# Another order around attention: prompt results normed as rows, first weights and hidden chunks fetched and split earlier

## The edit

- **Start.** The gate half of the first weight block is loaded ahead of the pooling weights, with a semaphore of its own (`first_in`); ACT writes its high part after the first mixer copy and that of the up half after the last; DVE's two subtractions move likewise. The split of chunk 3 moves ahead of the loop of stage 2; the state rows move into it, to f = 6. The hidden chunks change places (first twelve in `regE`, last ten in `regD`), so the wait for the stored state moves from f = 3 to f = 12.
- **Down products.** PE counts each of the first four tiles of its last chunk as it is done with it (`u_free`); ACT and DVE split hidden chunks 0 to 3 ahead of the norm of chunk 21.
- **Projections.** The gate sums of the prompt move from i = 18 to i = 20, those of the sample to i = 21; the turn of the gates for the output moves from c = 3 to c = 6, its copies from i = 20 to i = 23.
- **Prompt attention.** `norm_p` goes. `values` has its operands exchanged, so its result is queries x 64 features; `o_rows` (DVE) norms four blocks at a time, `o_turn` (PE) turns them back, `copy_o` is one copy. The loops are one pass less deep.
- **Sample attention and w_o.** `s_copy` moves from DVE to ACT, `s_out` has two copies instead of four, the order of all queues is new, and six of the eight steps of the first `w_o` product stand ahead of the last `s_values`. SP's loads of expert pieces 8 and 1 wait for later events.

```diff
@@ sync
+            load_gu(0, 0)
             load(U_POOL, ...)
-            for b in range(BLK):
...
+            load_gu(0, 1)
+            for b in range(1, BLK):
                 for half in range(2):
+                    load_gu(b, half)
...
-            sp.wait_ge(S("pv_mm"), 2 * H)
+            sp.wait_ge(S("o_mm"), KC)
             load_piece(0, 8)
...
             load_piece(0, 0)
+            sp.wait_ge(S("wo_lo"), 3)
             load_piece(0, 1)
@@ tensor
+                        if f == FC - 1 and half == 1 and k < 4:
+                            m.then_inc(S("u_free"), 1)
...
             def probs_T(n):
-                pe.wait_ge(S("p_norm"), n + 1)
+                pe.wait_ge(S("p_exp"), n + 1)
...
             def values(n):
-                at = NP * (h % 2) + 128 * qt
+                at = 128 * qt + HD * (h % 2)
                 for t in range(qt + 1):
-                    m = mm(P[5 + c % 2][:, at:at + 128], vtok[:, t, 128 * c:128 * c + 128],
-                           PTp[:, n % 2, 128 * t:128 * t + 128], t == 0, t == qt)
+                    m = mm(P[5 + c % 2][:, at:at + HD], PTp[:, n % 2, 128 * t:128 * t + 128],
+                           vtok[:, t, HD * h:HD * h + HD], t == 0, t == qt)
+            def o_turn(c):
+                pe.wait_ge(S("o_rows"), c + 1)
+                for qt in range(2):
+                    m = pe.transpose(P[5 + c % 2][:, NP + 128 * qt:NP + 128 * qt + 128], orow[:, c % 2, qt, :], ident[:, :])
+                m.then_inc(S("o_mm"), 1)
...
-            for n in range(NA + 4):
+            for n in range(NA + 5):
                 if n < NA:
                     scores(n)
-                if n in (NA, NA + 2):
-                    s_scores((n - NA) // 2)
+                if n == NA:
+                    s_scores(0)
+                if 2 <= n < NA + 2:
+                    probs_T(n - 2)
                 if 3 <= n < NA + 3:
-                    probs_T(n - 3)
-                if n >= 4:
-                    values(n - 4)
+                    values(n - 3)
+                if n == NA + 1:
+                    s_scores(1)
+                if n >= 8 and n % 4 == 0:
+                    o_turn((n - 8) // 4)
...
             for j in range(4):
                 s_turn(j)
                 if j < 2:
+                    keys_out(2 * j)
                     s_scores(j + 2)
-                s_values(j)
+                    s_values(j)
+                    keys_out(2 * j + 1)
+                elif j == 2:
+                    s_values(2)
+                else:
+                    keys_out(4)
+                    keys_out(5)
+                    pe.wait_ge(S("wo_lo"), 1)
+                    pe.wait_ge(S("ps_exp"), 4)
+                    out_products(0, range(KC - 2))
+                    s_values(3)
@@ scalar
-                if c == 3:
-                    arrived(act, U_GU)
-                if c in (3, 5):
+                if c in (0, 7):
+                    act.wait_ge(S(f"arrived{U_GU % SLOTS}" if c else "first_in"), 16)
...
+            ffn_high(3)
...
                 act.wait_ge(S("ffn_hm"), v % FC + 1)
-                if v < 8:
+                if v < 4:
+                    act.wait_ge(S("u_free"), v + 1)
+                elif v < 8:
                     act.wait_ge(S("ffn_gu"), FC)
...
+                if f == FC - 1:
+                    for v in range(4):
+                        hid_high(v)
                 act.wait_ge(S("ffn_gn"), 2 * f + 1)
...
             s_exp(1)
+            s_copy(0)
+            keys(0)
             wo_high(0)
-            keys(0)
             s_exp(2)
             keys(1)
-            wo_high(1)
+            s_copy(1)
+            keys(2)
             o_high(0)
-            keys(2)
             s_exp(3)
             keys(3)
+            s_copy(2)
+            o_high(1)
+            wo_high(1)
+            s_copy(3)
+            keys(4)
+            o_high(2)
+            keys(5)
+            o_high(3)
             wo_high(2)
...
@@ vector
+                if f == FC - 1:
+                    for v in range(4):
+                        hid_low(v)
...
-            def norm_p(n):
...
+            def o_rows(c):
+                dve.wait_ge(S("pv_mm"), 4 * c + 4)
+                if c >= 2:
+                    dve.wait_ge(S("o_mm"), c - 1)
+                sums = 8 + 4 * (c % 2)
+                then(dve.reciprocal(stat[:, 4:8], stat[:, sums:sums + 4]))
...
+                dve.tensor_tensor(by_head(orow[:, c % 2]...), by_head(P[5 + c % 2][:, 0:NP]), ..., ALU.mult).then_inc(S("o_rows"), 1)
...
+            s_norm(0)
             s_negmax(1)
-            s_norm(0)
+            o_rows(KC - 1)
+            copy_o(KC - 1)
+            s_norm(1)
             wo_low(0)
-            for j in range(4):
...
+            s_negmax(2)
+            s_out(0)
+            o_low(0)
+            s_norm(2)
+            s_negmax(3)
+            s_out(1)
+            s_norm(3)
+            o_low(1)
+            wo_low(1)
+            s_out(2)
+            o_low(2)
+            s_out(3)
             o_low(3)
+            wo_low(2)
```

More of the change, by code:

```diff
@@ L222, in through @@
         def through(n):
-            return sum(32 if U_GU <= x < U_DN else 16 for x in range(n % SLOTS, n + 1, SLOTS))
+            return sum(32 if U_GU < x < U_DN else 16 for x in range(n % SLOTS, n + 1, SLOTS))
         def arrived(eng, n):
@@ L329, in sweeps @@
                     sums(0)
-                rows(v)
+                if v >= 4:
+                    rows(v)
                 if v == 3:
@@ L976, in s_values, with out_products @@
                 m.then_inc(S("pvs_mm"), 1)
-                if j < 3:
-                    keys_out(2 * j + 1)
             arrived(pe, U_VC)
+            def out_products(d, ks):
+                w_h, w_l = o_part(w_hi, d // 2), o_part(w_lo, d // 2)
+                for k in ks:
+                    if d == 0 and k % 2 == 0:
+                        pe.wait_ge(S("o_lo"), k // 2 + 1)
+                    h, l = (a[:, k, 128 * (d % 2):128 * (d % 2) + 128] for a in (w_h, w_l))
+                    m = products(P[d % 2][:, 0:TOK], [(h, oTh[:, k, :]), (h, oTl[:, k, :]), (l, oTh[:, k, :])],
+                                 k == 0, k == KC - 1)
+                return m
             for j in range(4):
@@ L1009, in _ @@
             for d in range(KC):
-                if d % 2 == 0:
+                if d % 2 == 0 and d:
                     pe.wait_ge(S("wo_lo"), d // 2 + 1)
@@ L1013, in _ @@
                     pe.wait_ge(S("h2"), d - 1)
-                w_h, w_l = o_part(w_hi, d // 2), o_part(w_lo, d // 2)
-                for k in range(KC):
-                    if d == 0 and k % 2 == 0:
-                        pe.wait_ge(S("o_lo"), k // 2 + 1)
-                    h, l = (a[:, k, 128 * (d % 2):128 * (d % 2) + 128] for a in (w_h, w_l))
-                    m = products(P[d % 2][:, 0:TOK], [(h, oTh[:, k, :]), (h, oTl[:, k, :]), (l, oTh[:, k, :])],
-                                 k == 0, k == KC - 1)
+                m = out_products(d, range(KC) if d else range(KC - 2, KC))
                 m.then_inc(S("wo_mm"), 1)
@@ L1324, in keys @@
                         .then_inc(S("k_tok"), 1)
-            for n in range(NA + 3):
+            for n in range(NA + 2):
+                if n >= 2:
+                    copy_pt(n - 2)
                 if n < NA:
                     p_exp(n)
-                if n == NA + 2:
-                    s_exp(0)
-                if n >= 3:
-                    copy_pt(n - 3)
+            s_exp(0)
             def wo_high(g):
@@ L1697, in v_rows, with neg_parts @@
                 dve.tensor_copy(vtok[0:NS, 2, 128 * c:128 * c + 128], b[0:NS, 256:384]).then_inc(S("v_tok"), 1)
+            zero = lambda n: ones[0:H, 0:1].to_broadcast([H, n])
+            def neg_parts(a):
+                then(dve.tensor_scalar(a[0:H, :], a[0:H, :], -1.0, None, ALU.mult))
+                then(dve.tensor_tensor(a[32:32 + H, :], a[0:H, :], upper(a[0:H, :]), ALU.subtract))
+                dve.tensor_tensor(a[64:64 + H, :], a[32:32 + H, :], upper(a[32:32 + H, :]), ALU.subtract).then_inc(S("neg_ready"), 1)
             for i in range(3 * KC):
@@ L1836, in _ @@
                 then(dve.memset(Ps[i][:, PAST + NS:640], 0.0))
-            for n in range(NA + 4):
+            for n in range(NA + 2):
                 if n < NA:
                     negmax(n)
-                if 1 <= n <= NA:
-                    norm_p(n - 1)
-                if n == NA + 1:
+                if n == NA:
                     s_negmax(0)
-                if n >= 4 and (n - 4) % 4 == 3:
-                    copy_o((n - 4) // 4)
+                if n >= 9 and n % 4 == 1:
+                    copy_o((n - 9) // 4)
+                if n >= 7 and n % 4 == 3:
+                    o_rows((n - 7) // 4)
+            s_norm(0)
             s_negmax(1)
-            s_norm(0)
+            o_rows(KC - 1)
+            copy_o(KC - 1)
             def wo_low(g):
```

131 lines of the change are left out of this document (54 added, 77 removed).

## The computation

```python
s = jnp.einsum('bqhd,bkhd->bhqk', q, k).astype(jnp.float32) * (HEAD_DIM ** -0.5)
s = s + c_q[...] - c_k[...]                    # cumulated log forget gates
s = jnp.where(k_pos <= q_pos, s, -jnp.inf)
p = jax.nn.softmax(s, axis=-1).astype(v.dtype)
return jnp.einsum('bhqk,bkhd->bqhd', p, v)
```

## The kernel as it stood

| | |
|---|---|
| Median of 3 runs | 1265.63 us (1265.49 to 1266.49) |
| Profiled execution | 1261.93 us, of which the span from first to last instruction 1260.3 us |
| PE busy | 1207.9 us, 96% of the span |
| DVE busy | 986.2 us, 78% |
| ACT busy | 785.2 us, 62% |
| Granted TensorE clock, mean | 0.987 of full |

### One profiled run, no edit

How to read it: one execution, slowest core, us unless ns; L and a number is a source line. 1 busy time by engine, 2 the same in 40 slices (tenths; PEclk the granted TensorE clock), 3 DMA queues, 4 the chain that set the end, 5 groups by cost and what they waited for, 6 DMA issues and landing times.

```text
span 1260.3 us, 18227 instructions
## 1 busy us (share of the span) xinstructions
PE 1207.9 (96%) x6791; PEld 1049.6 (83%) x6793; DVE 986.2 (78%) x1042; ACT 785.2 (62%) x801; POOL 73.1 (6%) x116
## 2 busy tenths in 40 slices
PE   7999999999998898999999999999999999999996
PEld 6999999988876797888888888888888888888884
DVE  6754657676766547888888888888888888888996
ACT  5433355643254437777777777777777777777773
POOL 3502000000000003000000000000000000000110
PEclk9999999999999898999999999999999999999999
DMA  9999943242331526999999999999999999999971
GB/s 298 329 407 397 369 160 114 99 170 88 135 105 35 213 93 245 398 387 381 394 382 354 389 382 354 391 380 348 393 378 362 389 377 352 392 365 352 396 284 41
DMA packets 175930, 374.20 MB, mean 297 GB/s; under 512 B 6529, under 2 KB 46529, under 8 KB 175870
## 3 DMA queue, kind: packets, MB, share of 16 engines
q1 hardware_dynamic: 165086, 335.89, 73.4%
q0 software_dynamic: 9536, 33.31, 6.8%
q10 hardware_dynamic: 1248, 4.22, 0.8%
HBM read 341.14 MB, written 32.25 MB: 296 GB/s over the span
## 4 chain that ended last, share of the span: by engine, by line
PE 80%; DVE 10%; ACT 4%; issue 4%; DMA 1%; SPq 0%; DVEq 0%; ACTq 0%
PE P L647 78%; DVE w_lo L1930 2%; ACT w_hi L1391 2%; PE P L1100 1%; DVE xl L1938 1%; DMA ring<-in_w_ffn_gu 1%; DVE w_lo L1850 1%; DVE hTl L1959 0%; PE P L1067 0%; ACT w_hi L1339 0%; DVE hT L1954 0%; DVE stat L1785 0%; DVE regD L1945 0%; DVE w_lo L1540 0%; DVE regB L1797 0%
## 5 line engine op out<-in xcount | busy, mean ns | idle before, releaser
L1930 DVE TENSOR_TENSOR w_lo<-ring,w_hi 128x2048 fp32r<-128x2048 f32 x264 | 603.7, 2291 | 88.4 <-ACT w_hi L1391 87.5
L1391 ACT ACTIVATE w_hi<-ring 128x2048 fp32r<-128x2048 f32 x264 | 506.1, 1922 | 186.1 <-PE P L647 181.4
L647 PE MATMUL P<-w_hi,xh 128*128 128x512 f32 (+1 forms) x768 | 290.9, 379 | 4.6 <-DVE xl L1938 2.8
L647 PE MATMUL P<-w_hi,xl 128*128 128x512 f32 (+1 forms) x768 | 286.7, 373 | 0.0
L647 PE MATMUL P<-w_lo,xh 128*128 128x512 f32 (+1 forms) x768 | 286.4, 373 | 0.0
L647 PE MATMUL P<-uh,w_hi 128*128 128x288 f32 x720 | 215.2, 299 | 3.8 <-DVE ul L1591 2.0
L647 PE MATMUL P<-uh,w_lo 128*128 128x288 f32 x656 | 193.9, 296 | 0.0
L647 PE MATMUL P<-ul,w_hi 128*128 128x288 f32 x592 | 175.2, 296 | 0.0
L647 PEld LDWEIGHTS P<-w_hi,xh 128*128 128x128 f32 x768 | 145.5, 189 | 29.5 <-issue 3.0
L647 PEld LDWEIGHTS P<-w_hi,xl 128*128 128x128 f32 x768 | 145.5, 189 | 25.6
L647 PEld LDWEIGHTS P<-w_lo,xh 128*128 128x128 f32 x768 | 145.6, 190 | 23.6
(11 more groups left out here) (331 smaller groups left out, 1276.5 us busy)
## 6 DMA issues: line engine op xcount, KB each, us to landing
ring<-in_w_moe_gu SPq DMA_DIRECT2D x176, 1024.0 KB, 7.2
ring<-in_w_moe_down SPq DMA_DIRECT2D x88, 1024.0 KB, 7.2
ring<-in_w_ffn_gu SPq DMA_DIRECT2D x22, 1024.0 KB, 15.0
x_rows<-QS POOLq DMA_DIRECT2D x23, 512.0 KB, 11.4
ring<-in_w_ffn_down SPq DMA_DIRECT2D x4, 2816.0 KB, 15.7
y_rows<-QS POOLq DMA_DIRECT2D x19, 512.0 KB, 21.3
ring<-in_w_kvf SPq DMA_DIRECT2D x4, 2048.0 KB, 8.1
ring<-in_w_q SPq DMA_DIRECT2D x2, 2048.0 KB, 8.3
```

What stands on the lines that cost most here:

```text
L647: return pe.matmul(out, lhsT, rhs, start=start, stop=stop, **kw)
L1391: act.activation(w_hi[:, n % AHEAD, :], piece(n), ACT.Copy).then_inc(S("a_hi"), 1)
L1930: dve.tensor_tensor(w_lo[:, n % AHEAD, :], piece(n), w_hi[:, n % AHEAD, :].bitcast(F32), ALU.subtract)\
```

## Timing with the edit

Change in run time: -1.8%.

The changed kernel takes 1243.2 us (median of 4 runs, 1242.36 to 1244.06) against 1265.66 (1265.49 to 1266.49): a ratio of 0.9821, 95% interval 0.9804 to 0.9838. A second set of runs gave 1243.7 and 0.9833 (0.982 to 0.9846). The sign and the direction of every part were right; the size was not. Even the best bounds of all five terms, 20.8 us together, do not reach 22.5.

What follows compares the result with a forecast made beforehand. PE's own products were taken to bound the kernel before 490 us, gains coming only from its waits and lower clock. Five terms summed to 14.0 us: 1261.93 to 1247.9, plus 3.7 median offset gives 1251.6; range 1243.5 to 1259.

Steps and rivals of the forecast that it cites:

- Start: Mixer products and chunk 3: PE's waits of 1.75 and 1.48 us go, 3.2 us less; bounds 0.5 and 4.0.
- Hidden chunks: Before the down products: a 1.94 us wait and 1.7 of clock loss go, 3.6 us less; bounds 1.9 and 3.8.
- Gate sums: Projections: PE's wait for the key norm goes, 1.5 us less; bounds 0 and 1.6.
- Prompt loop: Prompt attention: a quad falls from 4.93 to 4.42 us, 3.6 us less over seven quads; bounds 0 and 4.4.
- Sample stage and first `w_o` product: Sample attention: idle cut into smaller pieces, one clock fall instead of two, 2.1 us less; bounds -2 and 7.
- The rival that the loop keeps its pace: Prompt loop: ACT's copies still release most waits, so no gain there; 1255.2 us, chance 0.14.
- the one that it falls to 1.2 GHz: Prompt loop: narrower values products and more transposes drop the clock; slower, 1278 us, chance 0.05.
- The rival of the narrow products: Prompt loop: values products of 64 columns take half their time, 4.5 us in all; 1247.1 us, chance 0.04.
- forecast waits of 1.45, 2.05, 0.95, 1.05 and 2.45: Sample stage: five of six PE waits left in the new queues; with the sixth, 1.1, together 9.05 us.
- no fall, and shorter waits: Sample stage: no clock fall (1.7 us) and waits 2 us shorter than forecast; 1247.9 us, chance 0.12.
- The rival that the first wait stays: Start: the pooling block lands after 19 us and PE's first wait remains; 1254.6 us, chance 0.05.
- the one that the new sample order costs more waits than it saves: Sample stage: weight split ahead of the maxima and dependence on ACT lose time; 1255.7 us, chance 0.10.

Runs made afterwards that it cites:

- experiment 1: The kernel before, unchanged, timed and profiled once more: 1265.79 us over 12 runs, profile at 1266.12.
- experiment 2: Changed kernel with the start alone taken back (old load order, splits between mixer copies, chunk 3 and state rows in old places): 1250.24 us.
- experiment 13: Changed kernel with six steps of the second `w_o` product ahead of the first's last two: 1246.96 us; with DVE's weight split and router weights also moved: 1239.56.
- experiment 11: Changed kernel with values products of 128 columns instead of 64, which leaves out the right prompt result: 1244.17 us.
- experiment 9: Changed kernel with the prompt loop alone taken back to that of before: 1253.5 us (0.9903).
- experiment 10: Changed kernel with the old prompt loop, group 0's norm moved ahead of the loop's last copy: 1253.94 us; group 1's maxima moved too: 1250.84.
- experiment 6: Changed kernel with splits of hidden chunks 0 to 3 back behind stage 2, plus 14 unread products in PE's wait: 1246.37 us.

## Afterwards

### Why the prediction was wrong

| Term | forecast | first two profiles | experiment 1's profile and the changed one | timed, the part taken out |
|---|---|---|---|---|
| Start | 3.2 | 2.0 | 6.0 | 6.5 |
| Hidden chunks | 3.6 | 3.8 | 3.8 | 1.9 |
| Gate sums | 1.5 | 2.0 | 1.9 | 1.6 |
| Prompt loop | 3.6 | 5.1 | 5.2 | 9.8 |
| Sample stage and first `w_o` product | 2.1 | 5.0 | 5.0 | 2.1 |
| Sum | 14.0 | 17.9 | 21.9 | 21.9 |

The cut between the start and the hidden chunks is DVE's norm of chunk 20, at 164.12 in the first profile of the kernel before:

```profile
164.12 0.46 DVE L1635 TENSOR_TENSOR regE<-P,rstd 128x288 f32<-128x288 f32 x1 [1.33 <-PE P L647]
```

**The step that failed first** is in the start term and the sum: 3.2 us were priced from the one execution with the early block, and then "the median is 3.7 us above that execution, so 1251.6" carried the 3.7 over as a constant. It was the start: in most executions the last half of the first weight block lands some 2.5 us later than in the one profiled, and PE pays the longer wait and the clock behind it (experiments 1 and 2). With the landing alike the start is worth 6.0. The change takes most of this loss away: with a landing at 20.09 its start keeps the clock at 1.00, and its profile (1243.83) lies inside its own runs. It does not take all of it: the chain of the changed kernel still begins with that load, and in the one profile of experiment 13 where the block landed at 17.58 the first down result came 1.8 us sooner (201.4). The offset is 4.4 (22.5 less 18.1) of the 8.5 us by which 22.5 exceeds 14.0.

**The prompt loop** was mis-sized: "each head should run at the fast one's pace: 4.42 a quad". The fast head still had a wait in it: its loads waited for ACT's copy.

```profile
370.95 0.52 PEld L647 LDWEIGHTS P<-ring,regD 128*128 128x128 f32 x4 [0.17 <-ACT ring L1305]
```

Without the norm PE waits nowhere: 28.88 us over seven quads is 4.13, below even the bound of 4.3. Over the forecast's seven quads that is 5.6 us instead of 3.6; over all 32 blocks it is 5.1. Why PE's work came out 1.2 us below the bound stays open; experiment 11 shows that the narrow products are not the reason. The rival that the loop keeps its pace and the one that it falls to 1.2 GHz are refuted; the clock was 1.00 in all 28.88 us. The latter's evidence was also misread: in 428 to 432 of the kernel before PE ran, from 429.96 on, `w_o` products of 288 columns, not products of 64. The rival of the narrow products named a time, 1247.1, some 4 us above the measured one, and experiment 11 refutes its cause.

**The sample stage** was mis-sized by 2.9. The walk through the queues held: forecast waits of 1.45, 2.05, 0.95, 1.05 and 2.45 were 1.27, 1.81, 0.86, 0.88 and 2.26 (0.20 and 2.06). The sixth, 1.1 for the residual sum, did not show, because PE ran the last products of the first `w_o` product at half clock (0.45 us each) and so came late to it; in the second profile of the changed kernel the clock held and a wait of 0.8 stood there, and the first residual sum came at the same time (418.6 and 418.5). In the forecast's own terms: waits of 7.1 us instead of 9.05, and a fall of the clock that cost 1.45 instead of 1.7 (13 products in 3.28 us, 1.83 in the second profile), make 4.4 of the 5.0. So the rival "no fall, and shorter waits" was met by half: shorter waits in the profile, no fall in one of the two executions.

What I did not see is whose gain this is: 3.5 of the 5.0 are the loop's, whose end lets DVE take the maxima of group 1 three microseconds earlier (experiments 9 and 10). The order alone is worth 2.1. That this is the forecast number is luck, since the forecast was for the whole stage.

**What held.** The hidden chunks: the wait and the clock behind it are 3.8 in the stage, and by experiment 6 about 1.6 of them are the clock's. The gate sums: 1.5 forecast, 1.6 timed, 1.9 to 2.0 in the traces. Experts as a block. Start: the wait for L1561 went, and so did that before chunk 3; but the up half of the first block reached ACT only at 20.09, which the sum allowed nothing for, and PE waited 0.9 for DVE's `ul` instead. The rival that the first wait stays did not come about, nor did the one that the new sample order costs more waits than it saves. The values products cost what they did, as the sum had it; the forecast had read that off their weight loads alone, and experiment 11 timed it.

The parts taken out one by one add up to 21.9 of 22.5. This is in part luck: the medians come from several chips, the hidden chunks' 1.9 is within their spread, and the loop and the sample order share what they gain. The two profiles with the landing alike give the sounder account. What stays open is why the first block lands 2.5 us earlier in some executions (two profiles of the twenty), and the spread of some 2 us in the routing.

### What to carry to other kernels

Compare a profile's own time with the median before using it: where they differ, find the stage that makes the difference first, since a change that removes this stage's wait can remove the offset too. In a loop bound by PE once its waits are gone, count PE's work, not the pace of its best pass; and look at the loop's end, where the queue order of two short instructions was worth more than half as much as the loop itself. A filled wait is a gain only if what is late next is moved with it (1247.0 against 1239.6 for the same filling).

### What the runs showed of the hardware

- The same wait is not always followed by a fall of the clock; why is open. Two executions of the changed kernel, the same 2.1 us wait near 412 us:

```profile
413.60:417.60 4.00, 3.58 (x16) 0.57 0.97 351
```
```profile
413.60:417.60 4.00, 3.66 (x27) 1.00 0.98 360
```

- The routing differs too. These pieces of the chain begin at different products; from the start of the first one's piece to its end it takes 11.1 us in one execution of the changed kernel, and the same work takes 9.7 in the other. That is 1.4 of the 2.4 us between the two. From 448 to 456 the clock stood at 0.51 and 0.50 in the first, at 0.75 and 0.68 in the other.

```profile
450.20 11.12 PE P L655 x62
```
```profile
452.18 7.27 PE P L655 x48
```
